# Decoder layer on eight cores: the residual update on VectorE, the attention tables loaded sooner, more stream places, and the last head pair's scaling and low parts on other engines

## The chip, the cores and the metric

The kernel runs on all 8 NeuronCores of one Trainium2 chip. Each core owns 128 of the 1024 query rows and computes them to the end; no core sends anything to another. The metric is the device time in microseconds of the slowest core. The kernel before takes 523.03 us, the median of three runs (521.46 to 523.06).

## What is computed

One layer of a hybrid decoder, x of 1024 x 1024 in float32, cut to what matters here:

```python
h = rms_norm(x, norm_mix_pre)
r_q, r_k, r_v, r_g, n_q, kc, vc, ks_, vs_, kw, vw, n_g, m_g = split(h @ w_in)
ret = silu(r_g) * group_norm_heads(retention(r_q, r_k, r_v), ret_gn_g)
# nsa: three attentions (compressed, selected, window) of 16 heads in 2 groups, ALiBi slopes,
# each softmax scaled by a sigmoid gate of its own per head
nsa = gf[0] * o_c + gf[1] * o_s + gf[2] * o_w
g_a, g_b = split(sigmoid(m_g), 2)
x = x + rms_norm((g_a * ret + g_b * nsa) @ w_out, norm_mix_post)      # first residual update
h = rms_norm(x, norm_ffn_pre)
u, v = split(h @ w_ffn_in, 2)                                          # 2816 columns each
x = x + rms_norm((silu(u) * v) @ w_ffn_out, norm_ffn_post)
x = x + sigmoid(rms(x) @ w_ple_gate) * (p @ w_ple)
```

## The kernel before

**Weights.** All weights pass through one stream (`WeightStream`, L234) of 146 units of 128 x 1024 float32 (512 KB; a few are smaller). A product in float32 is made of three products of rounded parts (`mm3`, L303): ScalarE copies a landed unit to its high part (`split_high`, L287), VectorE subtracts to get the low part (`split_low`, L295), TensorE uses both. There are four pairs of such parts, so w_hi of unit u waits until TensorE has used unit u-4. SyncE (SP) loads units in order (`load`, L280) into stage places, and before a load into a place it waits for both parts of the unit that was there. The waits stand in SP's one program, so a load that waits holds back all behind it. The order is: retention keys 0-3, values 4-11, queries 12-15, queries of the attention 16-27, values and keys 28-37, gates 38-61, `out0` 62-65, `out1` 66-69, then the feed-forward part, u0 70-73, v0 74-77, u1 78-81, v1 82-85, then f00, f01 and so on to unit 135, the `ple` units 136, 137 and the gate `pg0`, `pg1` 138-145. The stream has 5 places; `growth` (L244) adds four at unit 59 and six at unit 75, where memory of the attention has come free.

**Before the attention.** `KeysAndValues` makes keys, values and queries. Queries come out of TensorE in PSUM, and are split per head: ScalarE L907 (high, scaled by a constant of the head) and VectorE L971 (low), eight pieces of 96 x 128 for each of two groups. SP then waits for the last low part of the window keys and loads the three tables d_win, d_cmp and d_sel (distance or 1e30), which take the place where those keys were.

**Attention** (L1107) goes through eight pairs of heads in hand-written orders: `PE_ROUND`, `DVE_ROUND`, `ACT_ROUND` (L1095 to L1098), a letter and a number for a step. An upper-case step belongs to pair r, a lower-case one to pair r-1, and those of `i r m n o` run after the last pair only. B is VectorE's score plus table (L1285), y its scaling of selected probabilities (L1293), t TensorE's turning of them (L1361), h and l ScalarE's and VectorE's high and low part of what was turned (L1247, L1298), a the product with the values (L1373, L1374), o ScalarE's high part of the mix and n VectorE's low part of it, in three parts. GpSimd does small products, the gates' last step (L1194) and then, for the tail, `products` (L1583, L1585: two of 128 x 1024).

```python
DVE_ROUND = "B0 y0 l0 l1 B1 y1 l2 m0 B2 l3 l4 m1 w0 w1 l5 n0 l6 n1 B3 w2 g0 m2 n2".split()
ACT_ROUND = "h0 h1 w0 X0 h2 e0 X1 h3 h4 o0 w1 w2 h5 e1 h6 o1 X2 Z0 Z1 e2 f0 o2 X3".split()
```

**Tail** (L1517). `out0` and `out1` give the mix times w_out. The first norm N1 (`Norm`, L1411) squares it on ScalarE; GpSimd L1471 adds the mean and the epsilon and L1473 takes the power; VectorE L1485 and L1488 put the scaled result onto x_pre, which is x times the next gain, TensorE L1512 turns that in three parts and VectorE L1493 makes low parts. So the feed-forward part starts from x_pre, and the true residual x_own is updated beside it: ScalarE copies the two halves out of PSUM with the scale, GpSimd multiplies (L1466) and adds (L1469), and ScalarE squares the new x_own (`square_x`), from which comes the second scale, needed by `silu(0)` (L1619). Feed-forward runs in six chunks, with `hidden` (L1672), its turning, and its high and low parts. The second norm N2 does the same after f51 with x_own itself, then come the `ple` and `pg` units, the sigmoid, the last sum and the output.

## Time and profile before

| | |
|---|---|
| runs, median (lowest, highest) | 523.03 us (521.46, 523.06) |
| the profiled execution's own time | 522.59 us |
| its span, slowest core (core 4) | 520.8 us |
| spans of cores 0 to 7 | 519.4, 514.3, 520.4, 515.6, 520.8, 515.3, 515.3, 518.9 us |
| busy on core 4: TensorE, VectorE, ScalarE, GpSimd | 482.3, 360.5, 314.7, 64.8 us |

The span is from the first to the last instruction of the slowest core. The own time of that execution is 1.8 us more, which lies around the instructions. The rows below are all of this execution. Engines: PE is TensorE, DVE VectorE, ACT ScalarE, POOL GpSimd. A row's time in square brackets is how long the engine had stood idle before it, and what it waited for last.

### The profile page before, as it was taken

Reading aid. Unit: us, or ns where it says so; the run is one execution under the profiler, and the core shown is the slowest. Engines: PE = TensorE matmul, PEld = TensorE weight load, DVE = VectorE, ACT = ScalarE, POOL = GpSimd, SP = SyncE. Lnnn points to the kernel's source line nnn. Section 1 sums busy time; section 2 is a strip of 40 time slices with the busy share of each in tenths; the row PEclk is TensorE's granted clock in tenths of the full one; section 3 lists DMA queues with packets and bytes.
Section 4 is the critical chain, followed back from the end, with each engine's and each line's share of the span. In section 5 each row is a group of like instructions: output and inputs, shape, how many; then the busy total and the mean of one; then the engine's idle time right before and its main releaser. Section 6 shows DMA issues by size and latency. Waiting matters only on the chain.

```text
span 520.8 us, 6967 instructions; the slowest of 8 cores (514.3 to 520.8 us)
## 1 busy us (share of the span) xinstructions
PE 482.3 (93%) x2543; PEld 407.4 (78%) x2543; DVE 360.5 (69%) x535; ACT 314.7 (60%) x493; POOL 64.8 (12%) x74
## 2 busy tenths in 40 slices
PE   1999999999999999998999999999796899999966
PEld 0888788898789888997778888788674688888845
DVE  2710754357653644235889999999986999999876
ACT  3671544346744400216898888888575788878664
POOL 0003000200010000003322410411402500000011
PEclk9999999999999999999999999999998999999989
DMA  7995000297992411003633235851329999999961
GB/s 200 321 323 172 1 1 1 78 295 216 285 282 77 152 40 42 0 3 89 222 121 96 68 123 176 270 212 53 110 78 292 338 336 317 311 340 340 305 250 40
DMA packets 27666, 90.84 MB, mean 174 GB/s; under 512 B 3728, under 2 KB 4368, under 8 KB 27536
## 3 DMA queue, kind: packets, MB, share of 16 engines
q1 hardware_dynamic: 27632, 90.40, 54.4%
q8 instruction: 20, 0.33, 0.3%
q14 instruction: 14, 0.11, 0.1%
HBM read 89.86 MB, written 0.52 MB: 174 GB/s over the span
## 4 chain that ended last, share of the span: by engine, by line
PE 65%; DVE 14%; DMA 8%; ACT 8%; issue 4%; POOL 1%; SPq 0%; DVEq 0%; ACTq 0%; POOLq 0%
PE ps L306 19%; PE ps L307 18%; PE ps L308 18%; DMA stage<-in_weights 8%; DVE w_lo L295 5%; ACT w_hi L287 3%; PE ps L1361 3%; DVE probs_t_lo L1298 2%; PE ps L1373 2%; DVE probs L1285 2%; PE ps L1374 2%; PE ps L1047 1%; DVE probs L1293 1%; ACT probs_t_hi L1247 1%; ACT probs L1235 1%
## 5 line engine op out<-in xcount | busy, mean ns | idle before, releaser
L295 DVE TENSOR_TENSOR w_lo<-stage,w_hi 128x1024 fp32r<-128x1024 f32 (+2 forms) x146 | 178.8, 1255 | 28.6 <-ACT w_hi L287 26.4
L287 ACT ACTIVATE w_hi<-stage 128x1024 fp32r<-128x1024 f32 (+2 forms) x146 | 149.4, 1045 | 69.2 <-PE ps L308 53.4
L306 PE MATMUL ps<-w_hi,h_hi 128*128 128x512 f32 (+2 forms) x152 | 57.1, 376 | 13.0 <-DVE w_lo L295 13.0
L307 PE MATMUL ps<-w_lo,h_hi 128*128 128x512 f32 (+2 forms) x152 | 56.1, 369 | 0.0
L308 PE MATMUL ps<-w_hi,h_lo 128*128 128x512 f32 (+2 forms) x152 | 56.0, 369 | 0.0
L306 PE MATMUL ps<-w_hi,own_t_hi 128*128 128x512 f32 x120 | 49.1, 409 | 4.2 <-DVE w_lo L295 3.3
L307 PE MATMUL ps<-w_lo,own_t_hi 128*128 128x512 f32 x120 | 47.7, 398 | 0.0
L308 PE MATMUL ps<-w_hi,own_t_lo 128*128 128x512 f32 x120 | 47.7, 397 | 0.0
L306 PEld LDWEIGHTS ps<-w_hi,h_hi 128*128 128x128 f32 x152 | 29.3, 193 | 17.7 <-DVE w_lo L295 13.8
L1247 ACT ACTIVATE probs_t_hi<-ps 128x512 fp32r<-128x512 f32 x56 | 32.4, 595 | 16.5 <-PE ps L1374 10.2
L1298 DVE TENSOR_TENSOR probs_t_lo<-ps,probs_t_hi 128x512 fp32r<-128x512 f32 x56 | 37.0, 683 | 3.5 <-ACT probs_t_hi L1247 3.3
L1361 PE MATMUL ps<-ident,probs 128*128 128x128 f32 x224 | 32.7, 274 | 5.4 <-DVE probs_t_lo L1298 4.0
L306 PE MATMUL ps<-h_hi,w_hi 128*128 128x512 f32 (+2 forms) x104 | 37.6, 362 | 0.0
L307 PE MATMUL ps<-h_lo,w_hi 128*128 128x512 f32 (+2 forms) x104 | 37.5, 360 | 0.0
L308 PE MATMUL ps<-h_hi,w_lo 128*128 128x512 f32 (+2 forms) x104 | 37.5, 360 | 0.0
L1235 ACT ACTIVATE probs<-probs,least 128x640 f32<-128x640 f32 (+2 forms) x48 | 36.8, 770 | 1.0 <-DVE least L1285 1.0
L308 PEld LDWEIGHTS ps<-w_hi,h_lo 128*128 128x128 f32 x152 | 29.1, 192 | 4.7
L1361 PEld LDWEIGHTS ps<-ident,probs 128*128 128x128 f32 x224 | 25.4, 140 | 9.0 <-issue 4.8
L306 PEld LDWEIGHTS ps<-w_hi,own_t_hi 128*128 128x128 f32 x120 | 23.0, 192 | 12.0 <-DVE w_lo L295 4.3
L307 PEld LDWEIGHTS ps<-w_lo,h_hi 128*128 128x128 f32 x152 | 29.4, 193 | 3.8
L479 DVE TENSOR_TENSOR x_split_lo<-x_rows,x_split_hi 128x512 fp32r<-128x512 f32 x14 | 9.6, 691 | 26.9 <-ACT x_split_hi L427 26.9
L308 PEld LDWEIGHTS ps<-w_hi,own_t_lo 128*128 128x128 f32 x120 | 23.1, 192 | 5.0
(222 smaller groups left out, 995.3 us busy)
## 6 DMA issues: line engine op xcount, KB each, us to landing
stage<-in_weights SPq DMA_DIRECT2D x140, 512.0 KB, 11.5
x_rows<-in_x SPq DMA_DIRECT2D x8, 512.0 KB, 14.3
x_turned<-in_x_t SPq DMA_DIRECT2D x7, 512.0 KB, 11.8
stage<-in_weights SPq DMA_DIRECT2D x4, 304.0 KB, 5.1
w1k<-in_w_k SPq DMA_DIRECT2D x1, 1152.0 KB, 8.2
stage<-in_weights SPq DMA_DIRECT2D x2, 384.0 KB, 7.5
x_turned<-in_x_t SPq DMA_DIRECT2D x2, 256.0 KB, 6.8
dmat<-in_consts SPq DMA_DIRECT2D x1, 512.0 KB, 5.3
```

The costliest lines, as they stand in the source:

```text
L287: self.nc.scalar.activation(self.hi[u % self.PAIRS][:, 0:self.U.width(u)], self.stage(u), ACT.Copy)\
L295: self.nc.vector.tensor_tensor(self.lo[u % self.PAIRS][:, 0:w], self.stage(u), self.hi[u % self.PAIRS][:, 0:w].bitcast(F32), ALU.subtract)\
L306: nc.tensor.matmul(out, a[0], b[0], start=start, stop=False)
L307: nc.tensor.matmul(out, a[0], b[1], start=False, stop=False)
L308: return nc.tensor.matmul(out, a[1], b[0], start=False, stop=stop)
L1235: m = nc.scalar.activation(e[:, hh, a:a + size], e[:, hh, a:a + size], ACT.Exp, bias=self.least[:, slot, b, hh:hh + 1], scale=-1.0, accum_ ...
L1247: nc.scalar.activation(self.t_hi[:, i % 2, :], K.ps[:, 4 + i % 2, :], ACT.Copy).then_inc(self.high, 1)
L1285: m = nc.vector.tensor_tensor_reduce(e[:, hh, a:a + size], src, d[:], SLOPE[2 * pair + hh], 3e38, ALU.add, ALU.min, self.least[:, slot, b, ...
L1298: nc.vector.tensor_tensor(self.t_lo[:, i % 2, :], K.ps[:, 4 + i % 2, :], self.t_hi[:, i % 2, :].bitcast(F32), ALU.subtract)\
L1361: m = nc.tensor.transpose(K.ps[:, 4 + i % 2, col:col + P], self.E[pair % 2][:, hh, a:a + P], K.ident[:])
L1373: nc.tensor.matmul(self.O, v, self.t_hi[:, i % 2, cols], start=(n == 0 and c == 0), stop=False)
L1374: m = nc.tensor.matmul(self.O, v, self.t_lo[:, i % 2, cols], start=False, stop=(n == NBATCH - 1 and c == 1))
```

## The change

1. **Stream places.** `growth` adds four places at unit 59 as before, two at unit 69 (where gate values were) and nine at unit 77: 20 places in all, where there were 15. SP waits for steps of the attention between them.
2. **Tables.** d_win, d_cmp and d_sel are loaded as soon as the compression's hidden layer is made; the window keys lie elsewhere (`kw` at x + 12.75). Semaphores are shared, which gives offsets such as `AFTER_X`.
3. **Queries.** The constant per head is a new part `qs` of the constants; GpSimd multiplies nq, 128 x 1536, by it once, TensorE waits for that before it turns the queries, and high and low parts are made four heads at a time (96 x 512).
4. **Last pair.** For pair 7 VectorE makes only the weight (128 x 1), and ScalarE scales the selected probabilities (new steps s0, s1). The mix's low parts go from VectorE (n0, n1, n2) to GpSimd, behind `products`, and `products` waits for both scalings.
5. **Norms and update.** The sum of squares' mean is added by VectorE between an epsilon and a power on GpSimd. The update of x_own leaves ScalarE and GpSimd: `update` on VectorE, two instructions for each half, behind the low parts of the units up to 78 and up to 80. `square_x` moves from behind w_hi of unit 77 to behind that of unit 81, `silu(0)` and `hidden(0)` from behind the splits of unit 80 to behind those of unit 84, the turning of hidden part 0 from before v1 to behind its second unit, and its high and low part from behind the splits of unit 84 to behind those of unit 86.

The core of the difference:

```diff
@@ WeightStream.__init__ @@
-                       (U.at["out0"] + ahead + 4, [h + at for at in (4, 12, 20, 28)] + [z, z + 4])]
+                       (U.at["out0"] + ahead - 2, [x + 19.75, x + 23.75]),
+                       (U.at["out0"] + ahead + 6, [h + at for at in (40, 4, 12, 20, 28)] + [z, z + 4, x + 27.75, x + 14.75])]
@@ KeysAndValues @@
-        self.kw = K.place("kw", [DK, NG, WKEYS], F32, x)
+        self.kw = K.place("kw", [DK, NG, WKEYS], F32, x + 12.75)
+        pool.wait_ge(K.nq_out, len(QUERIES))
+        nq = K.nq[:].rearrange("p (h d) -> p h d", h=NH)
+        nc.gpsimd.tensor_tensor(nq, nq, K.const("qs").unsqueeze(2).to_broadcast([P, NH, DK]), ALU.mult).then_inc(self.q_scaled, 1)
...
-                for j in range(self.HPB):
-                    i = self.HPB * b + j
-                    nc.scalar.activation(K.q_hi[:, i, :], self.q_bank(b)[:, j * P:(j + 1) * P], ACT.Copy, scale=QSCALE[i])\
-                        .then_inc(self.q_high, 1)
+                heads = slice(self.HPB * b, self.HPB * (b + 1))
+                nc.scalar.activation(flat(K.q_hi[:, heads, :]), self.q_bank(b), ACT.Copy).then_inc(self.q_high, 1)
@@ Attention @@
-DVE_ROUND = "B0 y0 l0 l1 B1 y1 l2 m0 B2 l3 l4 m1 w0 w1 l5 n0 l6 n1 B3 w2 g0 m2 n2".split()
-ACT_ROUND = "h0 h1 w0 X0 h2 e0 X1 h3 h4 o0 w1 w2 h5 e1 h6 o1 X2 Z0 Z1 e2 f0 o2 X3".split()
+DVE_ROUND = "B0 y0 l0 l1 B1 y1 l2 m0 B2 l3 l4 m1 w0 w1 l5 l6 B3 w2 g0 m2".split()
+ACT_ROUND = "h0 s0 h1 s1 w0 X0 h2 e0 X1 h3 h4 o0 w1 w2 h5 e1 h6 o1 X2 Z0 Z1 e2 f0 o2 X3".split()
@@ Attention.sync @@
-        sp.wait_ge(K.kv_mapped, 2)
-        sp.wait_ge(K.kw_low, 2 * NG)
+        sp.wait_ge(K.cmp_hidden, 1)
         for name, dst, done in (("dwin", self.dwin, self.d_win), ("dcmp", self.dcmp, self.d_win), ("dsel", self.dsel, self.d_sel)):
...
+        K.tail_loads(sp)
+        S.load(sp, after_gates)
+        sp.wait_ge(self.gained, 4)
+        S.load(sp, after_scores)
+        sp.wait_ge(self.turned, self.nth(PAIRS - 1, 0))
+        S.load(sp, after_scores + 1)
+        sp.wait_ge(self.s_win, NH)
+        sp.wait_ge(self.s_sel, NH)
+        S.load(sp, after_scores + 5)
         sp.wait_ge(S.used, units_of(S, GATES[-1])[1])
+        S.load(sp, after_scores + 7)
@@ Attention.gpsimd @@
+        pool.wait_ge(self.c_sel, NH)
         K.tail_products(pool)
+        for n, part in enumerate(MIX_PARTS):
+            pool.wait_ge(self.m_high, n + 1)
+            nc.gpsimd.tensor_tensor(K.t_lo[:, part, :], K.nsa_t[:, part, :], K.t_hi[:, part, :].bitcast(F32), ALU.subtract)\
+                .then_inc(K.m_low, 1)
@@ Norm @@
+    def update(self, dve, half):
+        nc, cols = self.K.nc, halves[half]
+        dve.wait_ge(self.summed, len(self.PARTS))
+        nc.vector.scalar_tensor_tensor(out=self.y[:, cols], in0=self.K.ps[:, self.banks[half], :], scalar=self.rstd[:, 0:1],
+                                       in1=self.post[:, cols], op0=ALU.mult, op1=ALU.mult).then_inc(self.gained, 1)
+        dve.wait_ge(self.gained, half + 1)
+        nc.vector.tensor_tensor(self.x[:, cols], self.x[:, cols], self.y[:, cols], ALU.add).then_inc(self.added, 1)
@@ Norm.vector @@
-        dve.wait_ge(self.rstd_made, 1)
+        dve.wait_ge(self.first_eps, self.nth + 1)
+        dve.wait_ge(self.squared, self.thirds + 2)
+        nc.vector.tensor_scalar(self.ss[:, 1:2], self.ss[:, 1:2], self.ss[:, 3:4], None, ALU.add).then_inc(self.y_mean, 1)
+        dve.wait_ge(self.y_rstd, self.nth + 1)
@@ Tail.vector @@
+                    after = {"v0": {1: lambda: self.N1.update(dve, 0), 3: lambda: self.N1.update(dve, 1)},
+                             "u1": {3: lambda: hidden(0)}, "v1": {1: lambda: hidden_low(0)}}
```

SP's program where the last places are added, of the kernel before: the row of stage_56 is unit 74, whose place was unit 65's, and the six new places (stage_64 to stage_69) are units 75 to 80.

```order
L280 DMA stage_59<-in_weights 128x1024 [waits w_low_made,w_high_made]
L280 DMA stage_55<-in_weights 128x1024 [waits w_low_made,w_high_made]
L280 DMA stage_56<-in_weights 128x1024 [waits w_low_made,w_high_made]
L280 DMA stage_64<-in_weights 128x1024 [waits w_used,sel_scores,win_scores]
L280 DMA stage_65<-in_weights 128x1024
L280 DMA stage_66<-in_weights 128x1024
```

And of the change, where stage_56 is unit 76 and nine new places follow it.

```order
L284 DMA stage_59<-in_weights 128x1024 [waits w_low_made,w_high_made]
L284 DMA stage_55<-in_weights 128x1024 [waits w_low_made,w_high_made]
L284 DMA stage_56<-in_weights 128x1024 [waits w_low_made,w_high_made]
L284 DMA stage_66<-in_weights 128x1024 [waits turned_p]
L284 DMA stage_67<-in_weights 128x1024 [waits sel_scores,win_scores]
L284 DMA stage_68<-in_weights 128x1024
```

Behind it the load that waits for unit 65's low part has moved by two units, and the new places still stand behind it.

VectorE's program in the feed-forward part before, from the low part of unit 76 to that of unit 82.

```order
L295 TENSOR_TENSOR w_lo_74<-stage_65,w_hi_70 128x1024
L295 TENSOR_TENSOR w_lo_75<-stage_66,w_hi_71 128x1024
L295 TENSOR_TENSOR w_lo_76<-stage_67,w_hi_72 128x1024
L295 TENSOR_TENSOR w_lo_77<-stage_68,w_hi_73 128x1024
L295 TENSOR_TENSOR w_lo_74<-stage_69,w_hi_70 128x1024
L1672 SCALAR_TENSOR_TENSOR ffn_hidden<-ps,n_mix_rstd,ffn_gate 128x512
L295 TENSOR_TENSOR w_lo_75<-stage_57,w_hi_71 128x1024
L295 TENSOR_TENSOR w_lo_76<-stage_58,w_hi_72 128x1024
```

And of the change, from the low part of unit 77 (stage_66) to `hidden(0)`.

```order
L299 TENSOR_TENSOR w_lo_80<-stage_66,w_hi_76 128x1024
L299 TENSOR_TENSOR w_lo_81<-stage_67,w_hi_77 128x1024
L1510 SCALAR_TENSOR_TENSOR y<-ps,n_mix_rstd,row_mix_post 128x512
L1513 TENSOR_TENSOR x_own<-x_own,y 128x512
L299 TENSOR_TENSOR w_lo_82<-stage_68,w_hi_78 128x1024
L299 TENSOR_TENSOR w_lo_79<-stage_69,w_hi_75 128x1024
L1510 SCALAR_TENSOR_TENSOR y<-ps,n_mix_rstd,row_mix_post 128x512
L1513 TENSOR_TENSOR x_own<-x_own,y 128x512
L299 TENSOR_TENSOR w_lo_80<-stage_70,w_hi_76 128x1024
L299 TENSOR_TENSOR w_lo_81<-stage_71,w_hi_77 128x1024
L299 TENSOR_TENSOR w_lo_82<-stage_72,w_hi_78 128x1024
L299 TENSOR_TENSOR w_lo_79<-stage_73,w_hi_75 128x1024
L1716 SCALAR_TENSOR_TENSOR ffn_hidden<-ps,n_mix_rstd,ffn_gate 128x512
```

Four instructions of `update` now stand between low parts, and `hidden(0)` stands four units later.

GpSimd's program at the end of the attention, before.

```order
L1194 TENSOR_SCALAR gates<-gates 128x512 [waits gate_out]
L1583 TENSOR_TENSOR x_pre<-x_own,row_ffn_pre 128x1024 [waits tail_landed]
L1585 TENSOR_TENSOR row_ffn_pre<-row_ffn_pre,row_mix_post 128x1024 [waits x_gained]
L1471 TENSOR_SCALAR n_mix_ss<-n_mix_ss 128x1 [waits n_mix_squared]
L1473 TENSOR_TENSOR n_mix_rstd<-n_mix_ss,power 128x1 [waits n_mix_mean]
L1466 TENSOR_TENSOR ple_sig<-ple_sig,row_mix_post 128x512 [waits n_mix_y_out]
L1469 TENSOR_TENSOR x_own<-x_own,ple_sig 128x512 [waits n_mix_y_gained]
L1466 TENSOR_TENSOR ple_sig<-ple_sig,row_mix_post 128x512 [waits n_mix_y_out]
L1469 TENSOR_TENSOR x_own<-x_own,ple_sig 128x512 [waits n_mix_y_gained]
```

And of the change.

```order
L1216 TENSOR_SCALAR gates<-gates 128x512 [waits gate_out]
L1629 TENSOR_TENSOR x_pre<-x_own,row_ffn_pre 128x1024 [waits x_turned5_landed_then_tail,sel_scaled]
L1631 TENSOR_TENSOR row_ffn_pre<-row_ffn_pre,row_mix_post 128x1024 [waits x_gained]
L1249 TENSOR_TENSOR own_t_lo<-nsa_t,own_t_hi 128x512 [waits mix_high]
L1249 TENSOR_TENSOR own_t_lo<-nsa_t,own_t_hi 128x384 [waits mix_high]
L1249 TENSOR_TENSOR own_t_lo<-nsa_t,own_t_hi 128x128 [waits mix_high]
L1498 TENSOR_SCALAR n_mix_ss<-n_mix_ss 128x1 [waits n_squared]
L1500 TENSOR_TENSOR n_mix_rstd<-n_mix_ss,power 128x1 [waits n_y_mean]
L1502 TENSOR_SCALAR n_mix_ss<-n_mix_ss 128x1 [waits n_squared]
L1504 TENSOR_TENSOR n_mix_rstd<-n_mix_ss,power 128x1 [waits n_mean]
```

The three low parts of the mix have come in behind `products`, which wait for the scaled probabilities, and the four operations of 128 x 512 on x_own have gone.

## Rows read from the trace of the kernel before

**Rows 1.** The page, parts 1 and 5 (busy, mean ns, idle before), core 4.
```profile
PE 482.3 (93%) x2543; PEld 407.4 (78%) x2543; DVE 360.5 (69%) x535; ACT 314.7 (60%) x493; POOL 64.8 (12%) x74
...
L295 DVE TENSOR_TENSOR w_lo<-stage,w_hi 128x1024 fp32r<-128x1024 f32 (+2 forms) x146 | 178.8, 1255 | 28.6 <-ACT w_hi L287 26.4
```

**Rows 2.** Spans and granted clocks of the cores.
```profile
core 1: 514.3 us, clock 0.996
...
core 4: 520.8 us, clock 0.992
```

**Rows 3.** Who TensorE waited for from 365 us: total, times, longest.
```profile
PE ps L306 <- DVE w_lo L295: 3.7, 6, 1.2
```

**Rows 4.** Timeline, start of attention, core 4: start, length, engine, line, [idle before].
```profile
243.34 1.67 DVE L971 SCALAR_TENSOR_TENSOR nq_split_lo<-ps,nq_split_hi 96x128 fp32r<-96x128 f32 x8 [0.37 <-ACT nq_split_hi L907]
...
245.85 0.82 DVE L1285 CUSTOM_DVE_ANT_0 probs<-ps,d_win 128x640 f32<-128x640 f32 x1 [0.84 <-issue]
...
246.97 0.47 PE L306 MATMUL ps<-kw_hi,nq_split_hi 96*128 96x512 f32 x1 [1.55 <-DVE least L1285]
```

**Rows 5.** Timeline, the same place on core 2.
```profile
243.61 0.81 DVE L1285 CUSTOM_DVE_ANT_0 probs<-ps,d_win 128x640 f32<-128x640 f32 x1
...
244.55 2.57 DVE L295 TENSOR_TENSOR w_lo<-stage,w_hi 128x1024 fp32r<-128x1024 f32 x1
```

**Rows 6.** Timeline, end of attention, core 4.
```profile
367.48 2.36 POOL L1583 TENSOR_TENSOR x_pre<-x_own,row_ffn_pre 128x1024 f32<-128x1024 f32 x1
...
368.07 2.31 DVE L1293 TENSOR_SCALAR probs<-probs,inv_total,branch_gate 128x1024 f32<-128x1024 f32 x1
...
369.91 2.70 POOL L1585 TENSOR_TENSOR row_ffn_pre<-row_ffn_pre,row_mix_post 128x1024 f32<-128x1024 f32 x1
370.31 1.27 DVE L1298 TENSOR_TENSOR probs_t_lo<-ps,probs_t_hi 128x512 fp32r<-128x512 f32 x2
...
371.13 0.63 PE L1361 MATMUL ps<-ident,probs 128*128 128x128 f32 x4 [1.82 <-DVE probs_t_lo L1298]
...
380.19 0.40 PE L306 MATMUL ps<-w_hi,own_t_hi 128*128 128x512 f32 x1
```

**Rows 7.** Windows: TensorE, load, VectorE, ScalarE, GpSimd busy, clock, DMA share, GB/s.
```profile
375.00:385.00 10.00, 7.90 (x43) 6.43 (x44) 7.71 (x16) 5.96 (x10) 0.00 (x0) 1.00 0.00 0
384.70:504.80 120.10, 111.00 (x481) 88.35 (x482) 106.03 (x104) 90.80 (x106) 12.25 (x10) 0.97 0.96 315
501.00:506.00 5.00, 4.37 (x14) 3.54 (x15) 3.29 (x6) 1.08 (x4) 0.00 (x0) 0.66 0.47 190
...
430.00:440.00 10.00, 10.00 (x45) 8.28 (x45) 8.95 (x9) 8.07 (x10) 0.00 (x0) 1.00 1.01 323
```

**Rows 8.** Timeline, norm of the mix and first FFN units, core 4.
```profile
393.69 0.56 POOL L1473 TENSOR_TENSOR n_mix_rstd<-n_mix_ss,power 128x1 f32<-128x1 f32 x1
...
396.59 0.74 DVE L1485 SCALAR_TENSOR_TENSOR y<-ps,n_mix_rstd,row_ffn_pre 128x512 f32<-128x512 f32 x1
...
397.36 0.69 DVE L1488 TENSOR_TENSOR x_pre<-x_pre,y 128x512 f32<-128x512 f32 x1
...
402.81 11.31 DVE L295 TENSOR_TENSOR w_lo<-stage,w_hi 128x1024 fp32r<-128x1024 f32 x7 [1.41 <-ACT w_hi L287]
...
405.13 0.50 PE L306 MATMUL ps<-w_hi,own_t_hi 128*128 128x512 f32 x1 [0.67 <-DVE w_lo L295]
...
406.31 2.15 POOL L1469 TENSOR_TENSOR x_own<-x_own,ple_sig 128x512 f32<-128x512 f32 x1
```

**Rows 9.** Who ScalarE waited for, end of the FFN, core 4.
```profile
ACT w_hi L287 <- DMA stage<-in_weights: 3.8, 7, 1.2
```

**Rows 10.** Who TensorE waited for at the last norm, core 4.
```profile
PE ps L1512 <- DVE x_own L1488: 2.1, 2, 1.7
PE ps L306 <- DVE own_t_lo L1493: 0.8, 1, 0.8
```

**Rows 11.** The same question at the same place on core 1.
```profile
PE ps L1512 <- DVE x_own L1488: 1.1, 2, 0.7
```

More of the change, by code:

```diff
@@ L86, in shape_constants @@
     put("ident", np.eye(P))
+    put("qs", np.array(QSCALE)[None, :])
     r = np.arange(SEQ)[None, :]
@@ L315, in units_of, with project_own @@
     return a, starts[starts.index(a) + 1]
-def project_own(K, pe, name, out, x_hi, x_lo, last=NK - 1, norm=None):
+def project_own(K, pe, name, out, x_hi, x_lo, last=NK - 1, norm=None, after={}):
     S = K.S
@@ L330, in project_own @@
         m.then_inc(S.used, 1)
+        if u - units_of(S, name)[0] in after:
+            after[u - units_of(S, name)[0]]()
 HB = HALF // P
@@ L363, in __init__ @@
         self.ss, self.square_inv = (K.place(n, [P, NT], F32, z + 40 + i / 32) for i, n in enumerate(("ss", "mean_inv")))
-        self.t_landed = [sem(f"x_turned_landed{k}") for k in range(NK + 1)]
+        then = ["dmat", "cmp", "d_win", "d_sel", "gn", "tail", "out", "", ""]
+        K.t_landed = self.t_landed = [sem(f"x_turned{k}_landed_then_{then[k]}") for k in range(NK + 1)]
         self.x_landed = K.S.landed[K.S.STAGES:K.S.STAGES + NT]
@@ L1262, in take @@
                 nc.scalar.activation(self.sig[:, gate, cols], K.ps[:, self.GATE_BANK, :], ACT.Tanh, scale=K.half_rstd[:]).then_inc(K.gate_out, 1)
+            elif step == "s":
+                last = PAIRS - 1
+                act.wait_ge(self.w_sel, n + 1)
+                act.wait_ge(self.c_sel, 2 * last)
+                sel = self.E[last % 2][:, n, E_SEL:E_SEL + SEQ]
+                nc.scalar.activation(sel, sel, ACT.Copy, scale=self.weight[:, last % 2, SEL, n:n + 1]).then_inc(self.c_sel, 1)
             elif step == "o":
@@ L1445, in scalar @@
             part, turned = self.turned_part(n)
-            act.wait_ge(self.turned, n + 1)
+            act.wait_ge(self.turned, self.thirds + n + 1)
             nc.scalar.activation(flat(K.t_hi[:, part, :]), turned, ACT.Copy).then_inc(self.high, 1)
-        if self.next_x is not None:
-            act.wait_ge(self.scaled, len(self.PARTS))
-            for half in range(2):
-                nc.scalar.activation(self.y_scaled[:, halves[half]], K.ps[:, self.banks[half], :], ACT.Copy, scale=self.rstd[:, 0:1])\
-                    .then_inc(self.y_out, 1)
     def square_x(self, act):
-        act.wait_ge(*((self.summed, len(self.PARTS)) if self.next_x is None else (self.added, 2)))
-        act.wait_ge(self.squared, 2)
+        act.wait_ge(*((self.summed, self.thirds + len(self.PARTS)) if self.next_x is None else (self.added, 2)))
+        act.wait_ge(self.squared, self.thirds + 2)
         self.squares(self.spare[:], self.x[:], 2).then_inc(self.squared, 1)
@@ L1513, in tensor @@
             m.then_inc(self.turned, 1)
-        pe.wait_ge(self.low, 1 + sum(tiles[0] >= part.stop for part in self.PARTS))
+        pe.wait_ge(self.low, self.thirds + 1 + sum(tiles[0] >= part.stop for part in self.PARTS))
 class Tail:
@@ L1563, in names, with split @@
         return [f"u{i}", f"v{i}"] if i < WHOLE else [f"u{i}"]
-    def split(self, split, engine, name):
+    def split(self, split, engine, name, after={}):
         a, b = units_of(self.K.S, name)
@@ L1568, in split @@
             split(engine, u + self.K.S.PAIRS)
+            if u - a in after:
+                after[u - a]()
     def loads(self, sp):
@@ L1610, in scalar @@
         high(act, self.end("u0") + S.PAIRS)
-        self.N1.square_x(act)
         def silu(i):
@@ L1630, in scalar @@
                 for name in self.names(i):
-                    self.split(high, act, name)
-                    if name == "u1":
-                        hidden_high(0)
-                    if name == ("u" if i else "v") + str(i):
+                    after = {"u1": {0: lambda: self.N1.square_x(act), 3: lambda: silu(0)}, "v1": {1: lambda: hidden_high(0)}}
+                    self.split(high, act, name, after.get(name, {}))
+                    if i and name == f"u{i}":
                         silu(i)
```

146 lines of the change are left out of this document (75 added, 71 removed).

## The prediction

> **What bounds the kernel now.** I read the page first. TensorE is busy for 93% of the span of the slowest core, VectorE 69%, ScalarE 60%, GpSimd 12% [rows 1]. So an edit is worth only what it takes out of TensorE's 38.5 us of idle time, or out of stretches in which TensorE runs slowly. Next I read the spans of the cores: 514.3 us on core 1, 520.8 us on core 4 [rows 2], with the same program. That difference of 6.5 us is delays that some cores have and others don't. Then I read whom TensorE waited for behind 365 us [rows 3], the timelines at the four places that the change touches, and the windows for the loading. The reader is to see four small losses: the start of the attention, its last pair, the first norm with the residual update behind it, and the last norm.
>
> The profiled execution had 522.59 us, 1.8 us above its span; the median of the runs is 0.44 us above it. I sum on the span and add both. A measurement of this kernel can tell about 0.3% from no change, here 1.6 us.
>
> **Start of the attention (tables, queries).** On core 4 the first B step starts at 245.85, after 0.84 us of idle time in which its tables were landing, and TensorE has stood 1.55 us before 246.97 [rows 4]. That looks like a gain of 0.84. But on core 2, where B starts at 243.61 without such a wait, the low part behind it takes 2.57 us, since GpSimd is making low parts of keys then [rows 5]. TensorE comes no sooner there, so the tables alone are worth about 0. Eight low parts of 96x128 take 1.67 us on VectorE [rows 4]; four times the width in one instruction saves the start-up of three in four, an estimate of 0.2 us for each engine on a chain of ScalarE, then VectorE: −0.4. GpSimd's multiplication of nq lies under the compression. Bounds: 0, if its wait on TensorE or the low part of 2.57 us eats it, and −0.9, if the table wait of 0.84 goes as well. I take **−0.4**.
>
> **Last pair.** GpSimd's x product runs 367.48 to 369.84, and the VectorE scaling at 368.07 takes 2.31 us beside it; TensorE stands 1.82 us before 371.13 [rows 6]. The change lets ScalarE scale and makes `products` wait for it. So that stall is the most that can go. But ScalarE now makes two scalings of 128x1024 (about 1.05 each, from w_hi [rows 1]) ahead of or between high parts h1 and h2 that TensorE needs as well. Writing the steps of this round out with these durations, I find the turned parts only 0.15 to 0.4 earlier, and the last products with the values 0.2 earlier. I take **−0.2**, with bounds 0 and −1.8.
>
> **Low parts of the mix on GpSimd.** `products` (2.36 + 2.70 us [rows 6]) now start when the scaling ends, near 372.8, and end near 378. The first low part, 128x512, then takes about 1.3 on GpSimd (an estimate: half of 2.36 [rows 6]; L1469 of the same size had 2.15 beside a busy VectorE [rows 8]) and ends near 379.5; `out0` starts on TensorE at 380.19 [rows 6]. The other two parts are due later. Nothing is late, by 0.7 us: **0**. The bound above comes from products that run slowly beside VectorE: (2.36 + 2.70) at the ratio 2.15/1.25 is 3.7 more, and less the 0.7 plus a slow low part of 1 more gives +4.0. What speaks against it is in the same rows: beside GpSimd's second product VectorE made two L1298 of 128x512 in 1.27 us, 0.64 each, while a w_lo of twice the size has 1.255 [rows 1]: not slowed. L1298 reads PSUM and one tile of SBUF; the slowed scaling reads SBUF alone. From 372 to 380 VectorE has chiefly L1298 and its like.
>
> The Trainium skill ("Perfetto Trace Analysis", Optimizing Scalar/DVE Operations) speaks against this part: GpSimd shares a read port of SBUF with VectorE, so moving operations between those two might not help. "SBUF — State Buffer" (Who interferes with whom) is narrower: a VectorE instruction with two inputs in SBUF contends with a GpSimd one that reads SBUF, one with at most one such input doesn't. By the second, the L1298 row agrees. By the first alone, the part would be a rival, D below.
>
> **First norm.** The mean moves from GpSimd to VectorE between two GpSimd operations. The power takes 0.56 on GpSimd, directly behind another [rows 8]; standing alone behind a semaphore from VectorE I give it up to 0.5 more. VectorE is anyway busy with low parts up to 393.5, so the shorter chain brings little. **+0.5**, bounds −0.4 and +0.5.
>
> **Residual update.** In before, ScalarE copies, GpSimd multiplies and adds, one of these 2.15 us long, and seven w_lo beside them take 11.31 us, 1.62 each, where the mean of all is 1.255 [rows 1, 8]: 2.6 us of VectorE's time goes to being slowed. TensorE waits for w_lo there, 0.67 at 405.13 [rows 8]; of the 3.7 us of such waits in all behind 365 us [rows 3], and with some slow starts beside them, I put 2.8 between units 74 and 85. After the change GpSimd is idle and VectorE has two more pairs of instructions, 0.74 + 0.69 each by L1485 and L1488 [rows 8], 2.86 us in all. VectorE thus has as much to do as before: the slowing of 2.6 goes, 2.86 comes. What changes is that they come one pair at a time. VectorE makes a w_lo in 1.15 to 1.25 and TensorE at full pace, 45 matmuls in 10 us [rows 7] and six to a unit, uses a unit in 1.33, so each pair of 1.43 puts w_lo behind, and the lead is partly won back in the two units between: stalls near units 81 and 82 of 0.5 and 0.9. `square_x`, `silu(0)` and `hidden(0)` come four units later, where `silu` no longer waits, but the turning waits 0.6. Sum of stalls about 1.8 in place of 2.8: **−1.0**. Bounds: −2.9, if the lead carries all, and +0.5, if the pairs cost their full 2.86 and half a microsecond for the later turning.
>
> **Stream places.** Between 375 and 385 no byte is loaded, and from 384.70 to 504.80 the DMA engines are busy at 0.96 with 315 GB/s [rows 7]: a unit in 1.66 us, 72 of them in 120. So the end is bound by loading on core 4: w_hi waits for a landing seven times, 3.8 us [rows 9]. The pause comes from SP's order. Unit 74 goes into the place of unit 65 and waits for its low part, made at 384.67, and the six free places are behind it. After the change unit 76 does this, and **nine free places are again behind it**. The change says ten more places; what it brings is two units loaded ahead, 2 × 1.66 = 3.3 us less of loading behind 385. The new waits of SP between them (last scores, the turned gates) are for things that are past at 385. At the last norm TensorE waits 2.1 + 0.8 us on core 4 and 1.1 on core 1 [rows 10, 11], which has no wait of w_hi for a load. Those 3.3 us ahead cover the difference of 1.8; I take **−1.5** (0 to −1.9). And TensorE has a granted clock of 0.66 from 501 to 506 on core 4 [rows 7], behind that idle time; core 1 has a mean clock of 0.996 against 0.992 [rows 2] and no such stretch. Five microseconds at 0.66 lose 1.7. If the waits go, it should go: **−1.5** (0 to −1.7).
>
> **Sum.** −0.4 − 0.2 + 0 + 0.5 − 1.0 − 1.5 − 1.5 = −4.1. Span 516.7, own time 518.5, on the median's footing 518.9. Cores 1, 3, 5 and 6, at 514 to 516, gain no more than the −1.1 of the first five terms, so they stay below. I say **518.7**.
>
> **Rivals.**
> A, this forecast: 518.7, **0.60**.
> B, better: the update's stalls vanish whole, −2.9 in place of −1.0, and the last pair gives back 0.8 us more of its 1.8: 2.7 less, 516.0. For it: the slowing of 11.31 against 7 × 1.2 is a fact, and VectorE's lead may be more than I give it. **0.17**.
> C, the loading's gain doesn't arrive: two units ahead are used up by the quicker feed-forward part, as the rate stays 315 GB/s, and the end waits for loads as before, half clock too. Then only −1.1 is left (or −2 with some of it): 521.9 to 521.0, say 521.5. For it: loading is busy to 0.96 in all of this stretch, and unhindered it gives 323 GB/s, no more than 3% above [rows 7]; a kernel that is quicker ahead meets it sooner. Against it: core 1 has the same loading and no wait. **0.18**, half of it within 0.3%.
> D, slower: VectorE and GpSimd block each other from 372.8 on. VectorE is busy for 7.71 of 10 us there [rows 7], so for some 5.5 of the 7.2 us up to 380. These would take 1.85 times as long (2.31 [rows 6] against 1.255 [rows 1] for a tile of that size), +4.7, and the low part on GpSimd +1.5: 6.2 against the 4.1 gained, 2.1 more than the median, 525.1. It is slower from the point where the two cost more than 4.1. Against it: the unslowed L1298 [rows 6]. **0.05**.
>
> **Range and chances.** A with its bounds on the last norm goes from 517.5 to 520.5; B adds 515.5; C adds up to 522.3. That leaves out D, the end of C and what is below B: range **515.5 to 522.3**. Faster by over 0.3% (below 521.46): A, B and half of C, 0.86. Within 0.3%: half of C, 0.09. Slower: D, 0.05.
>
> **What would show it.** Right: B0 without a wait for tables; the last pair's scaling on ScalarE at about 1.05; `products` starting near 373 and `out0` not waiting for a low part from GpSimd; w_lo at 1.15 to 1.25 between units 74 and 85, with TensorE's waits near 81 and 82 below a microsecond each; SP issuing two units ahead of its pause, the pause still there, and the others only behind it; no waits of w_hi for a load on the slowest core behind 480 us, and no clock of 0.66 behind 500. Wrong: a row of TensorE waiting for own_t_lo of L1249, L1298 above 0.9 us beside GpSimd, waits for w_lo of more than 3 us at the update, or the half clock still there at the end.

## The result and the profile after

The changed kernel takes 518.99 us (median of 13 runs), the kernel before 523.06 (13 runs). The ratio is 0.9938, with a 95% interval of 0.9919 to 0.9957: about 3.2 us less (2.2 to 4.2). The medians lie 4.1 us apart, but the ratio leaves out executions in the slower state, in which one die shows a lower granted clock (one of the 13 before, 574.46 us, and one of six in the version with the update at once). The slowest core of the profiled execution has a span of 517.3 us, where it had 520.8.

The page of the changed kernel, core 2, parts 1 and 5:

```profile
PE 482.4 (93%) x2543; PEld 407.4 (79%) x2543; DVE 356.1 (69%) x526; ACT 315.0 (61%) x481; POOL 60.4 (12%) x74
...
L299 DVE TENSOR_TENSOR w_lo<-stage,w_hi 128x1024 fp32r<-128x1024 f32 (+2 forms) x146 | 177.2, 1241 | 28.6 <-ACT w_hi L291 26.1
```

Against [rows 1] GpSimd and VectorE have each some 4.4 us less to do, TensorE the same. The spans of its cores (compare [rows 2]):

```profile
core 2: 517.3 us, clock 0.993
...
core 7: 513.0 us, clock 0.993
```

The spread has shrunk from 6.5 to 4.3 us. Here are the windows of the loading, on core 1 of the changed kernel first and core 2 below it (columns as in [rows 7]):

```profile
384.70:504.80 120.10, 112.28 (x492) 89.05 (x491) 108.25 (x114) 92.84 (x108) 4.98 (x8) 0.99 0.94 306
```

```profile
375.00:385.00 10.00, 8.60 (x46) 6.99 (x47) 6.74 (x12) 6.28 (x11) 4.77 (x4) 1.00 0.00 1
```

The pause from 375 to 385 us is still there, as unit 76 now waits in front of the nine free places. What has changed is the end: whom ScalarE waited for behind 440 us on core 2 has no row of a DMA any more, where [rows 9] had one:

```profile
ACT w_hi L291 <- PE ps L312: 7.7, 26, 0.4
ACT hidden_t_hi L1670 <- PE ps L1768: 2.5, 4, 0.7
```

Whom TensorE waited for behind 365 us, core 1 of the changed kernel (compare [rows 3, 10]):

```profile
PE ps L1555 <- DVE x_pre L1528: 3.9, 2, 3.5
PE ps L310 <- DVE w_lo L299: 2.4, 5, 0.8
PE ps L1405 <- DVE probs_t_lo L1335: 1.6, 4, 0.6
PE ps L1393 <- DVE probs_t_lo L1335: 1.3, 2, 0.8
PE ps L1555 <- DVE x_own L1528: 1.1, 2, 0.7
PE ps L1393 <- ACT probs L1295: 0.7, 1, 0.7
PE ps L1768 <- DVE ffn_hidden L1716: 0.5, 1, 0.5
```

A core's span holds a part that no edit here touches: the end of the low part of unit 37, ahead of the attention, lies between 190.1 and 195.5 us on the cores of all fourteen profiles, whatever the kernel. So I cut each core's trace at marks: that end, then TensorE's first matmul of `out0`, its first turning at N1, the end of its last turning there, its first of f00, of ple0, its first turning at N2, the last instruction. Medians of eight cores, each the difference of two times in the trace, in us (in brackets the largest of the eight):

| stretch ending at | before | change | places only | old places |
|---|---|---|---|---|
| out0 | 185.65 | 185.01 | 185.61 | 185.01 |
| first turning, N1 | 15.17 | 15.14 | 15.18 | 15.14 |
| last turning, N1 | 5.02 | 4.91 | 5.12 | 5.28 |
| f00 | 24.12 | 23.87 | 24.12 | 23.85 |
| ple0 | 70.19 (71.42) | 70.47 (70.48) | 70.20 (70.22) | 70.48 (70.48) |
| first turning, N2 | 3.95 (5.43) | 3.54 (3.54) | 3.57 (3.58) | 3.54 (4.65) |
| end | 19.59 (21.55) | 18.93 (19.05) | 19.08 (19.18) | 19.03 (20.74) |

In most stretches six to eight cores agree within 0.1 us, so these tell what a ratio of some rounds (0.25% either way) can't. They are of one execution of each kernel, though: what happens in some executions alone shows only in the ratio.

### The profile page after: what moved, and what is told of

Read it like the earlier page. It is cut to its first block, busy times and chain, and to the rows that moved or that the text cites. A ratio compares the mean times of both kernels' runs of the same rounds, so it can differ in the third digit from the quotient of the medians.

```text
span 517.3 us, 6947 instructions; the slowest of 8 cores (513.0 to 517.3 us)
## 1 busy us (share of the span) xinstructions
PE 482.4 (93%) x2543; PEld 407.4 (79%) x2543; DVE 356.1 (69%) x526; ACT 315.0 (61%) x481; POOL 60.4 (12%) x74
## 4 chain that ended last, share of the span: by engine, by line
PE 69%; DVE 14%; ACT 8%; DMA 4%; issue 4%; POOL 1%; SPq 0%; DVEq 0%; ACTq 0%; POOLq 0%
PE ps L310 20%; PE ps L311 20%; PE ps L312 19%; DVE w_lo L299 5%; PE ps L1393 3%; ACT w_hi L291 3%; DMA stage<-in_weights 3%; DVE probs_t_lo L1335 2%; PE ps L1405 2%; PE ps L1406 2%; DVE probs L1318 2%; PE ps L1055 1%; ACT probs_t_hi L1274 1%; ACT probs L1262 1%; DMA x_turned<-in_x_t 1%
```

## Experiments

**Places only.** The kernel before with the stream's new places and SP's waits for them, and the shared semaphores.

```diff
-                       (U.at["out0"] + ahead + 4, [h + at for at in (4, 12, 20, 28)] + [z, z + 4])]
+                       (U.at["out0"] + ahead - 2, [x + 19.75, x + 23.75]),
+                       (U.at["out0"] + ahead + 6, [h + at for at in (40, 4, 12, 20, 28)] + [z, z + 4, x + 27.75, x + 14.75])]
...
```

> The kernel before with only the stream places of the change (20 places, and the shared semaphores that they need); all else is as before. Theory (the loading gives most of the gain, and only on the cores whose w_hi waits for landings): ratio to before 0.994 to 0.996, about 3 us; no wait of w_hi for a load behind 480 us on any core, from the last FFN product to the end 24.0 to 24.2 us on all cores (before: 24.2 to 26.9), and the start of the attention, the last pair and the first FFN units unchanged. Rival (the loading is cured by the quicker parts ahead, or the gain is in the attention and the update): ratio 0.998 to 1.000 and waits of w_hi for loads on two to four cores.

Ratio 0.9953 (0.9928 to 0.9978), slowest span 517.1. No core waits for a landing, and the end takes at most 19.18 us on every core. The theory holds, but for one number: from the end of the last FFN matmul to the end of the program the cores take 22.5 to 22.6 us and not 24.0 to 24.2, and so did the undisturbed cores of the kernel before (22.5).

**Old places.** The changed kernel with the places of before (the same diff the other way round).

> The changed kernel with the stream places of before (15, the last six at unit 75). Theory: it loses the 3 us again, ratio to before 0.998 to 1.000, and two to four cores wait for landings behind 480 us, as before or a little more, since the part ahead is 0.6 us quicker and the loading is not. Rival (the rest of the change carries the gain): ratio 0.994 to 0.996.

Ratio 0.9982 (0.9955 to 1.001), slowest span 519.5. Four cores wait for landings. Whom ScalarE waited for on core 1, behind 440 us:

```profile
ACT w_hi L290 <- DMA stage<-in_weights: 1.8, 5, 0.7
```

By the ratios the places carry most of the gain, 0.9953 alone against 0.9982 for all the rest. The two intervals overlap (0.9955 to 0.9978), so it is the waits for landings that settle it: none on any core with the new places, some on four cores without.

**Update on ScalarE and GpSimd again**, in the changed kernel; squares, silu and hidden stay where the change put them:

```diff
...
+                nc.scalar.activation(self.y_scaled[:, halves[half]], K.ps[:, self.banks[half], :], ACT.Copy, scale=self.rstd[:, 0:1])\
+                    .then_inc(self.y_out, 1)
...
+                nc.gpsimd.tensor_tensor(self.y_scaled[:, cols], self.y_scaled[:, cols], self.post[:, cols], ALU.mult)\
...
+                nc.gpsimd.tensor_tensor(self.x[:, cols], self.x[:, cols], self.y_scaled[:, cols], ALU.add).then_inc(self.added, 1)
...
-                    after = {"v0": {1: lambda: self.N1.update(dve, 0), 3: lambda: self.N1.update(dve, 1)},
-                             "u1": {3: lambda: hidden(0)}, "v1": {1: lambda: hidden_low(0)}}
+                    after = {"u1": {3: lambda: hidden(0)}, "v1": {1: lambda: hidden_low(0)}}
```

> The changed kernel with the residual update back on ScalarE (two copies out of PSUM) and GpSimd (four operations of 128x512); squares, silu and hidden stay where the change put them. Theory of the prediction (the slowed w_lo cost TensorE 1.0 us more than VectorE's own update): from the low part of unit 66 to that of unit 86 it takes 1.0 us longer than the changed kernel's 37.5 (undisturbed cores). Second theory, from the trace after (the update costs the same either way, since the stalls of 0.49 and 0.60 behind it come from ScalarE, whose square of x waits for the update ahead of w_hi): within 0.3 us of the changed kernel. If GpSimd ends sooner than VectorE's last update did, the square of x no longer holds w_hi back, and it is up to 0.5 us quicker.

Ratio 0.9938 (0.9914 to 0.9962). f00 comes after 24.39 us, 0.52 later than in the changed kernel (on seven of the eight cores; core 2 has 24.40 against 24.53). VectorE and GpSimd on core 3:

```profile
399.53 12.40 DVE L299 TENSOR_TENSOR w_lo<-stage,w_hi 128x1024 fp32r<-128x1024 f32 x8 [1.41 <-ACT w_hi L291]
```

```profile
400.67 2.28 POOL L1510 TENSOR_TENSOR ple_sig<-ple_sig,row_mix_post 128x512 f32<-128x512 f32 x1
403.02 2.15 POOL L1513 TENSOR_TENSOR x_own<-x_own,ple_sig 128x512 f32<-128x512 f32 x1
```

Both are slowed by each other, and TensorE waits 0.67, 0.57 and 0.57 us as before. So the engine of the update is worth 0.5 us: between the two theories. Against the kernel before, this one has the squares, silu and hidden later and the new norm, and comes 0.27 later to f00 and 0.28 later to ple0.

**The square of x later**, behind w_hi of unit 83:

```diff
-"u1": {0: lambda: self.N1.square_x(act), 3: lambda: silu(0)}
+"u1": {2: lambda: self.N1.square_x(act), 3: lambda: silu(0)}
```

> The changed kernel with ScalarE's square of x two w_hi later (behind w_hi of unit 83 in place of unit 81). Second theory (ScalarE's wait for the update is what stalls TensorE at 413.9 and 416.1 by 0.49 and 0.60 us): both stalls go, and silu(0) comes 0 to 1 us later, hidden in VectorE's wait; from the low part of unit 66 to that of unit 86 0.5 to 1.0 us less. Rival (VectorE's 2.9 us of update are what stalls TensorE): the stalls stay within 0.2 us of what they were.

f00 after 23.74 us, 0.13 sooner, where 0.5 to 1.0 was expected. The stall of 0.60 goes, the one of 0.49 stays, and TensorE now waits 1.2 us for `hidden`. What made the 0.60 stands in the changed kernel, core 3, ScalarE first and then VectorE:

```profile
411.62 1.06 ACT L1472 ACTIVATE squares<-x_own 128x1024 f32<-128x1024 f32 x1 [2.26 <-DVE x_own L1513]
```

```profile
413.75 3.49 DVE L299 TENSOR_TENSOR w_lo<-stage,w_hi 128x1024 fp32r<-128x1024 f32 x3 [1.03 <-ACT w_hi L291]
```

ScalarE stands 2.26 us at the square, since the update comes late, and the next w_hi is behind it. ScalarE on core 4 of the run with the later square:

```profile
414.01 1.28 ACT L1664 ACT_TABLE_LOAD   x1 [1.44 <-POOL n_mix_rstd L1504]
415.30 1.27 ACT L1664 ACTIVATE ffn_gate<-ps,n_mix_rstd 128x512 f32<-128x512 f32 x2
```

The second theory is half right: the stall of 0.60 is ScalarE's, that of 0.49 is not. The loading of the silu table stands behind the wait for the second scale, so a later square moves the stall instead of removing it.

The ratios of this run and of the next ones in the attention are 0.9921 (square), 0.9971 (mix), 0.9954 (last pair) and 0.9972 (queries). Their intervals all overlap that of the changed kernel, so for these edits only the stretches tell.

**Low parts of the mix on VectorE again:**

```diff
-DVE_ROUND = "... l4 m1 w0 w1 l5 l6 B3 w2 g0 m2".split()
+DVE_ROUND = "... l4 m1 w0 w1 l5 n0 l6 n1 B3 w2 g0 m2 n2".split()
```

> The changed kernel with the low parts of the mix back on VectorE (three instructions); GpSimd still waits for the scaled probabilities before its two products. Theory: on GpSimd they are ready in time and on VectorE too, so from the first B step to out0 it takes the changed kernel's 135.5 us within 0.3. Rival (VectorE and GpSimd block each other): it is quicker by more than 1 us, with L1335 shorter. Rival (VectorE is too full, the move did bring something): 0.5 to 1.5 us slower, with TensorE waiting for own_t_lo.

out0 after 185.30 us, 0.29 later. In the hand-written order n0 stands ahead of l6, the last low part of the turned probabilities, and TensorE waits 1.9 for these where it waits 1.6. VectorE on core 1:

```profile
376.70 0.68 DVE L1353 TENSOR_TENSOR own_t_lo<-nsa_t,own_t_hi 128x512 fp32r<-128x512 f32 x1
377.30 0.68 DVE L1331 TENSOR_TENSOR probs_t_lo<-ps,probs_t_hi 128x512 fp32r<-128x512 f32 x1
```

**Last pair's scaling on VectorE again**, `products` no longer waiting for it:

```diff
-ACT_ROUND = "h0 s0 h1 s1 w0 ...
+ACT_ROUND = "h0 h1 w0 ...
-        pool.wait_ge(self.c_sel, NH)
...
```

> The changed kernel with the last pair's scaling back on VectorE, and GpSimd's products no longer waiting for it; the low parts of the mix stay on GpSimd. Theory: the scaling beside the products is slowed again to 2.3 us, TensorE stands 1.8 us for it, and from the window keys' low part to out0 it takes 0.2 us longer than the changed kernel's 173.15. If the scaling on ScalarE brings more than I worked out, up to 1.8 us longer. If ScalarE's high parts behind its scaling cost as much, 0.

out0 after 184.91, 0.10 sooner than in the changed kernel, where 0.2 later was expected. VectorE on core 1 of this run, and then ScalarE on core 1 of the changed kernel:

```profile
367.20 2.33 DVE L1325 TENSOR_SCALAR probs<-probs,inv_total,branch_gate 128x1024 f32<-128x1024 f32 x1
...
370.83 1.47 DVE L1325 TENSOR_SCALAR probs<-probs,inv_total,branch_gate 128x1024 f32<-128x1024 f32 x1
```

```profile
368.17 1.14 ACT L1295 ACTIVATE probs<-probs,weight 128x1024 f32<-128x1024 f32 x1
369.20 0.59 ACT L1274 ACTIVATE probs_t_hi<-ps 128x512 fp32r<-128x512 f32 x1
370.81 1.15 ACT L1295 ACTIVATE probs<-probs,weight 128x1024 f32<-128x1024 f32 x1 [1.02 <-DVE weight L1326]
```

With the scaling on ScalarE the stall of 1.8 us goes, but high and low parts come later, and TensorE waits 0.53, 0.33, 0.71 and 0.55 in place of the 1.8 and of 0.5 for the second scaling.

**Places at unit 74** in place of 77, so that none stands behind a wait for unit 65:

```diff
-(U.at["out0"] + ahead + 6, [h + at
+(U.at["out0"] + ahead + 3, [h + at
```

> The changed kernel with the nine last places added at unit 74 in place of 77, so that no load that waits for unit 65 stands ahead of them. Theory (two units ahead are enough, since no w_hi waits for a landing any more): the pause of the loading between 375 and 385 us goes, and the time stays that of the changed kernel within 0.2%. Rival (the end is still bound by loading on the slowest core): 1 to 2 us quicker.

Ratio 0.9957 (0.994 to 0.9974). The pause goes on core 2:

```profile
375.00:385.00 10.00, 9.02 (x43) 7.02 (x42) 6.79 (x10) 6.94 (x11) 1.84 (x3) 1.00 0.58 188
```

and no stretch gets shorter (f00 23.86, ple0 70.46, end 18.93). Two units ahead were enough here.

**Tables late**, behind the window keys' low parts as before:

```diff
-        sp.wait_ge(K.cmp_hidden, 1)
+        sp.wait_ge(K.kv_mapped, 2)
+        sp.wait_ge(K.kw_low, 2 * NG)
...
```

> The changed kernel with the three tables loaded when they were before (behind the window keys' low parts), to other memory than the keys. Theory: the low part slowed beside GpSimd ends last there anyway, so tables that come 1 to 3 us later cost 0 to 0.2 us from the window keys' low part to out0. Rival: the wait for them was the loss, 0.5 to 1.0 us longer, of the 0.63 that the change gained there.

out0 after 185.02 us against 185.01 in the median, but core 3 has 185.48. VectorE on core 3:

```profile
244.80 0.82 DVE L1317 CUSTOM_DVE_ANT_0 probs<-ps,d_win 128x640 f32<-128x640 f32 x1 [1.78 <-DMA d_cmp<-in_consts]
```

Five of the eight cores wait for the tables. Waits up to 0.3 us cost nothing, 1.41 on core 0 cost 0.10, and these 1.78 cost 0.47. No core of the changed kernel waits for them. On one core (7) w_hi waited 0.8 us for landings again. The ratio is 1.0004 (0.9976 to 1.0032), and this interval lies wholly above that of the changed kernel. The profiled execution, 517.54 us, is the fastest of ten (up to 523.91), so its stretches don't show what the others lost. So the tables are worth 0.01 in the median core of this execution; that they are worth more in others is what the ratio says, and the cause of that stays open.

**Queries old:** 16 pieces on each engine.

```diff
-                nc.scalar.activation(flat(K.q_hi[:, heads, :]), self.q_bank(b), ACT.Copy).then_inc(self.q_high, 1)
+                for j in range(self.HPB):
...
+                    nc.scalar.activation(K.q_hi[:, i, :], self.q_bank(b)[:, j * P:(j + 1) * P], ACT.Copy, scale=QSCALE[i])
```

> The changed kernel with the queries' high and low parts in 16 pieces of 96x128 on each engine, scaled there, and without GpSimd's multiplication. Theory: 0.45 us longer up to out0 (what is left of the 0.64 that the change gained there, once the low parts' 0.29 and the last pair's loss of 0.10 are taken off), and nothing elsewhere. Rival (the low part slowed beside GpSimd sets the end there anyway): 0 to 0.1.

out0 after 185.45, 0.44 later, nothing elsewhere. VectorE needs 1.67 us for eight pieces, and on core 1 of the changed kernel:

```profile
242.60 1.29 DVE L980 TENSOR_TENSOR nq_split_lo<-ps,nq_split_hi 96x512 fp32r<-96x512 f32 x2 [0.20 <-ACT nq_split_hi L918]
243.81 0.81 DVE L1318 CUSTOM_DVE_ANT_0 probs<-ps,d_win 128x640 f32<-128x640 f32 x1
```

**Update sooner.** VectorE stands idle for 1.49 us ahead of the third low part at N1 in the changed kernel. This version puts the first half there and the second behind w_lo of unit 77. It also puts `silu(0)`, `hidden(0)` and the turning back to where they were in the kernel before, the square behind w_hi of unit 79, and the last pair's scaling back on VectorE:

```diff
         meanwhile()
+        if self.next_x is not None: self.update(dve, 0)
         low(2)
...
-                    after = {"v0": {1: lambda: self.N1.update(dve, 0), 3: lambda: self.N1.update(dve, 1)},
-                             "u1": {3: lambda: hidden(0)}, "v1": {1: lambda: hidden_low(0)}}
+                    after = {"u0": {3: lambda: self.N1.update(dve, 1)}, "v0": {3: lambda: hidden(0)}, "u1": {3: lambda: hidden_low(0)}}
...
```

> The changed kernel with the update sooner: VectorE's first half stands where it waits for the third high part at the first norm (1.49 us idle there in the trace after), the second behind w_lo of unit 77; the square of x behind w_hi of unit 79, silu(0), hidden(0) and the turning of its part where they were in the kernel before; the last pair's scaling on VectorE again (0.1 us quicker in the run of that alone). Theory (TensorE's stalls at the update are a question of place: a full half of the update is free in an idle stretch, and the later hidden(0) costs 0.27 us ahead of f00 and 0.28 behind it): from the end of the turning to f00 22.8 to 23.3 us in place of 23.87, from there to ple 70.2 in place of 70.47; in all 0.8 to 1.3 us quicker than the changed kernel, ratio to before 0.991 to 0.993. Rival (VectorE is short of time in these units wherever the update stands): 23.7 to 24.1 and 70.2.

Median 516.26 us, ratio 0.9924 (0.9899 to 0.9949). f00 after 22.49, ple0 70.19: 1.66 us less than the change, more than I expected. One stall is left, 1.1 us. ScalarE and VectorE on core 1:

```profile
408.75 1.28 ACT L1661 ACT_TABLE_LOAD   x1 [0.83 <-POOL n_mix_rstd L1499]
```

```profile
410.84 0.75 DVE L1713 SCALAR_TENSOR_TENSOR ffn_hidden<-ps,n_mix_rstd,ffn_gate 128x512 f32<-128x512 f32 x1 [1.47 <-ACT ffn_gate L1661]
```

The silu waits for the second scale, `hidden(0)` waits for the silu, and the low part of a unit stands behind it. But on core 3 w_hi waits for landings, and the clock was low again behind:

```profile
ACT w_hi L291 <- DMA stage<-in_weights: 1.6, 3, 0.7
```

```profile
496.00:502.00 6.00, 4.97 (x16) 3.68 (x16) 4.52 (x7) 2.15 (x5) 0.35 (x1) 0.72 0.15 60
```

That core takes 21.22 us for its end, where the others take 18.9 to 19.1.

**Update at once:** as the version before, with `self.update(dve, 1)` right behind `low(2)`, the square behind w_hi of unit 78.

> As the kernel before it, but both halves of the update at once: the first ahead of the third low part, the second right behind it, and the square of x behind w_hi of unit 78. Theory: the second half meets no idle stretch and makes w_lo of unit 75 and 76 late by up to 1.4 us less the lead; TensorE waits 0.3 to 1.0 us there, and no more later, so 22.8 to 23.8 us from the turning to f00. Rival (its lead of nearly a unit carries this): no wait, and 0.3 us quicker than the other version.

Median 515.54 us, ratio 0.9905 (0.9876 to 0.9934). f00 after 21.36: on core 3 TensorE has no wait left between the last turning and f00. The 0.3 to 1.0 us that I expected TensorE to wait didn't come, and against the version before it is 1.1 sooner, not the rival's 0.3. On core 1 the table load starts at 407.37, without a wait for the scale. VectorE on core 1:

```profile
396.95 0.75 DVE L1505 SCALAR_TENSOR_TENSOR y<-ps,n_mix_rstd,row_mix_post 128x512 f32<-128x512 f32 x1
397.73 0.69 DVE L1508 TENSOR_TENSOR x_own<-x_own,y 128x512 f32<-128x512 f32 x1
398.34 0.68 DVE L1528 TENSOR_TENSOR own_t_lo<-ps,own_t_hi 128x512 fp32r<-128x512 f32 x1
398.94 0.74 DVE L1505 SCALAR_TENSOR_TENSOR y<-ps,n_mix_rstd,row_mix_post 128x512 f32<-128x512 f32 x1
399.72 0.69 DVE L1508 TENSOR_TENSOR x_own<-x_own,y 128x512 f32<-128x512 f32 x1
400.33 4.62 DVE L299 TENSOR_TENSOR w_lo<-stage,w_hi 128x1024 fp32r<-128x1024 f32 x4
```

**Both:** at once, and the places at unit 74.

> The version with the update at once, and the nine last stream places at unit 74 in place of 77. In the version with the update sooner one core waited 1.6 us for landings again and ran 2.2 us longer behind the last turning, and in the one with the update at once one core waited 0.2: the loading's lead is short again as the first FFN units go quicker. Theory: with the pause of the loading gone no w_hi waits for a landing on any core, and the end is 18.9 to 19.1 us on all eight; the median is the same as without, or up to 1 us less, ratio to before 0.988 to 0.992. Rival (the loading from unit 59 on has a rate too low for the end whatever the pause was): waits for landings stay on one core or more.

Median 515.84 us, ratio 0.9902 (0.9874 to 0.9931): the same as without, and no wait for a landing on any core. The intervals of the last two kernels still overlap that of the changed one by a little (0.9919 to 0.9934 and 0.9931), but every core of theirs reaches f00 at least 1.9 us sooner, and no other stretch gives back more than 0.3 in the median core: both beat the changed kernel.

## Why the prediction was right, and where it was not

The predicted time, 518.7, lies 0.3 us from the median, and the likeliest case, A, came. A part of this closeness is luck: a fall of 4.3 us was forecast, the medians give 4.1, and the ratio gives 3.2 with an interval that ends at 4.2. The terms didn't all come out:

- **Start of the attention**, −0.4: the queries measured −0.44, the tables 0.01 in the median core. Right in size. Its reason, that TensorE comes no sooner for the tables, holds for short waits only: one core lost 0.47 by a wait of 1.78.
- **Last pair**, −0.2: it measured +0.10. The mechanism was right (most of the 1.8 comes back as later high and low parts), the sign of a small rest was not. ScalarE's two scalings took 1.14 and 1.15 us, where I had 1.05 from a w_hi.
- **Low parts on GpSimd**, 0: −0.29. That they would not be late was right. What I left out is what VectorE no longer does ahead of l6. Rival D has nothing for it. GpSimd and below it VectorE on core 1 of the changed kernel:

```profile
372.05 2.38 POOL L1629 TENSOR_TENSOR x_pre<-x_own,row_ffn_pre 128x1024 f32<-128x1024 f32 x1 [5.23 <-ACT probs L1295]
374.50 2.37 POOL L1631 TENSOR_TENSOR row_ffn_pre<-row_ffn_pre,row_mix_post 128x1024 f32<-128x1024 f32 x1
376.84 1.27 POOL L1249 TENSOR_TENSOR own_t_lo<-nsa_t,own_t_hi 128x512 fp32r<-128x512 f32 x1
```

```profile
374.47 1.28 DVE L1335 TENSOR_TENSOR probs_t_lo<-ps,probs_t_hi 128x512 fp32r<-128x512 f32 x2
```

  Neither engine is slowed; a scaling took 2.33 beside a product, in the run with the last pair on VectorE. The Trainium skill's "SBUF — State Buffer" (Who interferes with whom) has it so: one input in SBUF outside the two-port modes doesn't contend, `tensor_scalar` can enter such a mode. By the Trainium skill's "Perfetto Trace Analysis" (Optimizing Scalar/DVE Operations) the move might not have helped; the run says it did.
- **First norm**, +0.5: −0.03. The power alone behind a semaphore takes 0.57 us, as it took 0.56; my allowance was for nothing. From ple0 on, the change is 0.18 quicker than the places alone, which I had not counted: 0.03 up to the first turning of N2, where the same edit acts, and 0.15 behind it. The edit of the norm was not tried alone, and the cause of the 0.15 stays open.
- **Residual update**, −1.0: this is the step that failed. Measured −0.25 up to f00 and +0.28 behind it, together 0. The 2.8 us lost before was right: with all of it gone, f00 comes after 21.36 us, 2.76 sooner than in the kernel before. The 1.8 for what takes its place was too small; it was 2.8. The three stalls that the prediction names, 0.5, 0.9 and 0.6, already add up to 2.0.

  TensorE's time from unit to unit shows the rest: 1.36 us undisturbed; 2.18, 2.23 and 2.23 in the kernel before (core 3); in the changed one 2.01, 2.26 and 2.40, in which TensorE waits 0.49, 0.60 and 0.44 and starts slowly behind each wait, the last with the turning in it. So the places were foreseen, and the sizes about. But the second is not VectorE's lead running out, as the prediction has it: it is ScalarE's square, which waits 2.26 us for the update in front of w_hi, and it goes when the square is moved.

  Between and behind these come units of 1.51, 1.51 and 1.74, and the 0.28 behind f00: 1.0 us more that I had put at nothing. With `silu(0)` and `hidden(0)` back in their old places the 0.28 goes (ple0 after 70.19). ScalarE has there a table load of 1.28, two silus and the late w_hi in a row: the later `silu` is not free. Taken apart by the runs, the other engine brings 0.52 and the later order (with the norm's edit) costs 0.27 and 0.28.
- **Stream places**, −1.5 and −1.5 for the waits and the clock: against the places alone, core 4 had lost 1.64 up to the first turning of N2 and 2.1 behind it, 3.75 together, and core 2 4.9, a part of it ahead of ple0. All of it went, on every core. The term was a little small (the 2.1 lies past its bound of 1.7); its reason (two units ahead, and no more, through the wait in front of the free places) is what the runs show. Rival C falls.

On core 4's footing these sum to −4.6, where I had −4.1: the update (1.0 too good) and the last pair (0.3) were offset by the norms (0.7 too bad), the low parts (0.3) and the places (0.75). Core 4 itself takes 4.4 us less from the mark ahead of the attention to its end (326.3, then 321.9). The slowest core after is another, core 2, with a late start (its mark at 194.5) and a longer stretch at the lower clock at N1, so the program gains less.

Still open: whether the loading has enough lead in every execution. Of ten profiles with the places of the change three have a core with such waits (0.8 us with the tables late, 1.6 with the update sooner, 0.2 with it at once); the two with places at unit 74 have none, but these are sixteen cores, and their medians are no better.

## What to carry to other kernels

A small piece of work beside the main stream should stand where its engine is idle anyway, and what waits for it should not stand in front of the stream on another engine. Between low parts, with squares and silus later, the four instructions brought TensorE to f00 2.5 us later than at the idle stretch with squares and silus sooner. The two were moved together, so the share of each is not shown; the rows show both at work, VectorE's lead (0.49) and ScalarE's square (0.60). Before adding buffers to a queue that works in order, look for the load that waits in front of the free ones; here two units ahead were worth 2.5 us by the ratio and 3.75 on core 4, and a lead that goes beyond them added nothing. And cut the trace of every core at marks when cores differ: an edit of 0.1 us shows in a stretch, and not in a ratio.
